# Last expert pair: gate before up, its rows added to the tokens through products with a slot-by-token weight matrix

**Profiler page.** One profiled execution on the slowest core, in us unless ns is written; L12 is line 12 of the kernel. 1 busy time (PEld: TensorE's weight loads), 2 busy tenths in 40 slices (PEclk: granted clock), 3 DMA queues, 4 the chain that ended last, 5 costly groups with the idle time before them and its releaser, 6 DMA issues.

```text
span 674.3 us, 7053 instructions
## 1 busy us (share of the span) xinstructions
PE 569.1 (84%) x2560; PEld 305.9 (45%) x2560; DVE 186.8 (28%) x544; ACT 142.3 (21%) x359; POOL 62.2 (9%) x86
## 2 busy tenths in 40 slices
PE   3899999999989999899998659998787887777810
PEld 2447457754667855655655434542222222222200
DVE  3100222245553241212546631210000001010137
ACT  4200222323332340223312112121111111011013
POOL 3000000000000000000000210211111111110016
PEclk9799999999998999999998759998888889798865
DMA  9997180200025000711100658999999999999554
GB/s 304 311 320 272 63 312 1 63 0 1 0 92 221 1 1 0 286 57 64 49 14 32 243 201 334 391 418 417 418 417 417 414 415 420 404 418 389 193 219 196
DMA packets 48045, 148.14 MB, mean 220 GB/s; under 512 B 9186, under 2 KB 21474, under 8 KB 39824
## 3 DMA queue, kind: packets, MB, share of 16 engines
q1 hardware_dynamic: 39048, 138.99, 53.3%
q0 software_dynamic: 4608, 8.40, 3.3%
q10 hardware_dynamic: 4360, 0.36, 0.6%
HBM read 139.31 MB, written 16.81 MB: 232 GB/s over the span
## 4 chain that ended last, share of the span: by engine, by line
PE 70%; DMA 17%; DVE 5%; issue 3%; POOL 2%; ACT 1%; SPq 1%; POOLq 0%; DVEq 0%; ACTq 0%
PE bank_P L799 17%; DMA ring<-in_w_up_dram 14%; PE bank_S L965 13%; PE bank_P L887 9%; PE bank_P L810 6%; PE bank_O L871 4%; PE bank_S L841 4%; PE bank_T L859 3%; PE bank_P L803 2%; PE bank_O L991 2%; PE bank_P L991 2%; PE bank_T L771 1%; PE bank_P L820 1%; PE bank_P L902 1%; PE bank_T L931 1%
## 5 line engine op out<-in xcount | busy, mean ns | idle before, releaser
L965 PE MATMUL bank_S<-ring,gb 128*64 128x512 f32 x480 | 123.2, 672 | 36.4 <-issue 20.7
L799 PE MATMUL bank_P<-hT,ring 128*128 128x512 f32 x256 | 124.8, 619 | 0.7 <-ACT hT L594 0.7
L965 PEld LDWEIGHTS bank_S<-ring,gb 128*64 128x64 f32 x480 | 39.3, 153 | 118.8 <-issue 118.8
L642 ACT ACTIVATE sc<-sc,negmax 128x128 f32<-128x128 f32 (+3 forms) x80 | 44.3, 554 | 113.2 <-DVE negmax L1212 113.2
L799 PEld LDWEIGHTS bank_P<-hT,ring 128*128 128x128 f32 x256 | 45.8, 196 | 47.4 <-issue 44.9
L887 PE MATMUL bank_P<-ring,vv 128*128 128x512 f32 x128 | 61.4, 612 | 1.9 <-ACT vv L594 1.9
L1212 DVE CUSTOM_DVE_ANT_0 sc<-bank_S,gb 128x128 f32<-128x128 f32 (+3 forms) x80 | 36.4, 489 | 91.8 <-PE bank_S L841 47.8
L871 PEld LDWEIGHTS bank_O<-vv,pt 128*128 128x128 f32 x320 | 45.8, 194 | 20.6 <-issue 15.8
L1346 DVE COPY sc<-bank_S 128x256 f32<-128x256 f32 x16 | 6.8, 424 | 150.6 <-PE bank_S L973 150.6
L810 PE MATMUL bank_P<-ring,hT 128*128 128x256 f32 x192 | 46.1, 384 | 0.0
L871 PE MATMUL bank_O<-vv,pt 128*128 128x64 f32 x320 | 43.8, 268 | 2.8 <-ACT pt L594 2.8
(11 more groups left out here) (157 smaller groups left out, 491.1 us busy)
## 6 DMA issues: line engine op xcount, KB each, us to landing
ring<-in_w_down_dram SPq DMA_DIRECT2D x32, 1024.0 KB, 22.3
ring<-in_w_gate_dram SPq DMA_DIRECT2D x30, 1024.0 KB, 14.1
ring<-in_w_up_dram SPq DMA_DIRECT2D x30, 1024.0 KB, 19.1
ring<-in_w_in_dram SPq DMA_DIRECT2D x11, 1024.0 KB, 14.1
ring<-in_w_out_dram SPq DMA_DIRECT2D x4, 1024.0 KB, 8.1
y_scratch<-junk SPq DMA_DIRECT2D x1, 4096.0 KB, 16.5
ring<-y_scratch SPq DMA_DIRECT2D x8, 512.0 KB, 7.0
gb<-table_scratch SPq DMA_DIRECT2D x3, 1024.0 KB, 6.1
```

The costliest lines, as they stand in the source:

```text
L642: act.activation(e, e, ACT.Exp, bias=negmax[:, t:t + 1], scale=-1.0, accum_out=lsum[:, t:t + 1]).then_inc(s_exp, 1)
L799: last = pe.matmul(o[:], w[:, step, (g % 2) * P:(g % 2 + 1) * P], hT[:, step, :], start=(step == 0), stop=(step == KC - 1))
L965: last = pe.matmul(half_of(sbank[j], z), x_of(c), gate_up(b)[:, c, :, :], start=(c == 0), stop=(c == KC - 1))
```

**Starting point.**

| | us |
|---|---|
| time, median of 3 runs | 677.46 |
| span of the profiled execution | 674.3 |
| TensorE busy | 569.1 (84%) |
| VectorE busy | 186.8 (28%) |
| ScalarE busy | 142.3 (21%) |
| GpSimd busy | 62.2 (9%) |
| chain that ended last: PE / DMA / DVE / POOL | 70% / 17% / 5% / 2% |
| bytes read and written in DRAM | 139.31 MB, 16.81 MB |

**Task.**

```python
def hier_moe(h, ...):                      # h: the 512 tokens after a norm
    g_idx = argmax(g_logits); g_w = g_prob[g_idx]            # one of 4 groups
    top_v, top_i = lax.top_k(e_logits, 2)                    # two of the 8 experts in it
    comb = g_w * softmax(top_v)
    combine = sum(one_hot(expert_id, 32) * comb, axis=1)     # tokens x 32
    for e in range(32):
        hid = silu(t @ w_gate[e]) * (t @ w_up[e])            # w_gate, w_up: 1024 x 256
        out = out + combine[:, e:e + 1] * (hid @ w_down[e])  # w_down: 256 x 1024
x = x + hier_moe(rmsnorm(x, ln2), ...)
return rmsnorm(x, ln_f)
```

**Change tried.** The loads of the last pair are issued in another order: down of pair 14, then both gates of pair 15, both ups, then down of pair 15; before, gate and up of both experts of pair 15 came ahead of down of pair 14. TensorE does down of pair 14 before gate of pair 15, then gate and up as separate products 256 columns wide, in two PSUM banks. The last pair's rows are not scattered any more. VectorE builds, early in the expert part, a matrix of tokens by slots that holds the combine weight where a token sits in a slot (`choice`); TensorE turns it, and eight products of it with `yrow` give the last pair's share for all tokens, which VectorE adds to `xo` from PSUM. The read-back of `y_scratch` is issued once the stores of pairs 0 to 14 have landed, into gate/up buffers 0 and 1. VectorE's weighted sums over the read-back come after its copy of pair 15's turned hidden rows. The output tiles move to ring chunks 8 and 11, and the branch's register is read earlier on two engines.

```diff
+        iota_c = sb("iota_c", [P, CAP], BF16)
...
+        wlast = sb("wlast", [P, 2, NT, 2])
...
-        ybuf = ring[:, 0:4, :].rearrange("p a b -> p (a b)").rearrange("p (i k n) -> p i k n", i=NT, k=2)
-        orow = ring[:, 4:6, :].rearrange("p a b -> p (a b)").rearrange("p (i n) -> p i n", i=NT)
+
+
+        ybuf = [ring[:, t, :].rearrange("p (k n) -> p k n", k=2) for t in (0, 1, 3, 4)]
+        orow = [ring[:, t, z * D:(z + 1) * D] for t in (8, 11) for z in range(2)]
+
+        choice = pt[:, 0, :].rearrange("p (i s) -> p i s", i=NT)
+        choiceT = pt[:, 1, :].rearrange("p (i t) -> p i t", i=NT)
+        last_bank = {(0, 0): "P0", (1, 0): "P1", (2, 0): "T0", (3, 0): "T1",
+                     (0, 1): "S0", (1, 1): "S1", (2, 1): "O0", (3, 1): "O1"}
+        last_order = [(0, 0), (1, 0), (0, 1), (1, 1), (2, 0), (2, 1), (3, 0), (3, 1)]
...
             last_it = E // 4 - 1
-            pair_gate_up(last_it, 1, 2 * last_it)
             pair_down(last_it, 0)
+            sp.wait_ge(s_gu, 2 * last_it)
+            for z in range(2):
+                load_gate_up(sp, E - 2 + z, 2 + z, (0,))
+            for z in range(2):
+                dst, src = expert_chunks(E - 2 + z, 2 + z)[1]
+                sp.dma_start(dst, src).then_inc(s_uplast[z], 16)
             pair_down(last_it, 1)
+
+            sp.wait_ge(s_yst[0], 16 * (PAIRS // 2))
+            sp.wait_ge(s_yst[1], 16 * (PAIRS // 2 - 1))
+            for i in range(NT):
+                for k in range(2):
+                    r0 = k * S + i * P
+                    sp.dma_start(ybuf[i][:, k, :], y_d[r0:r0 + P, :]).then_inc(s_yg[2 * i + k], 16)
+
             sp.wait_ge(s_crowd, 1)
-            sp.wait_ge(s_down, PAIRS)
             with sp.register("sp_crowd") as r:
...
                 with sp.If(sp.snap(r) > CAP):
+                    sp.wait_ge(s_down, PAIRS)
+                    sp.wait_ge(s_sum, 2 * NT)
...
-            for j in range(2):
-                sp.wait_ge(s_yst[j], 16 * (PAIRS // 2))
-            for i in range(NT):
-                for k in range(2):
-                    r0 = k * S + i * P
-                    sp.dma_start(ybuf[:, i, k], y_d[r0:r0 + P, :]).then_inc(s_yg[2 * i + k], 16)
...
-                sp.dma_start(out[0, i * P:(i + 1) * P, :], orow[:, i, :]).then_inc(s_out, 16)
+                sp.dma_start(out[0, i * P:(i + 1) * P, :], orow[i]).then_inc(s_out, 16)
...
+                      allow_small_or_imprecise_dtypes=True).then_inc(s_const, 1)
+            pool.iota(iota_c[:], [[1, CAP]], base=0, channel_multiplier=0,
                       allow_small_or_imprecise_dtypes=True).then_inc(s_const, 1)
...
-            for pair in range(PAIRS + 1):
+            for pair in range(PAIRS):
...
             pair_steps(1, 1)
+            act.wait_ge(s_crowd, 1)
+            r = ctx.enter_context(act.register("act_crowd"))
+            act.reg_load(r, crowd[0:1, 0:1])
+            crowded = act.snap(r) > CAP
             with act.Fori(2, E // 4 - 1, 1) as it:
...
             pair_steps(last_it, 0)
-            pair_steps(last_it, 1, last=True)
-            rows_out(last_it, 1)
...
+            rows_out(last_it, 0)
+            act.wait_ge(s_choiceT, 1)
+            act.activation(pt[:, 1, :], tbank[0][:], ACT.Copy).then_inc(s_chosen, 1)
+            act.wait_ge(s_gatelast, 1)
+            act.activation(gate_act[:, 1, :], sbank[1][:, 0:FE], ACT.Silu).then_inc(s_silu, 1)
+            act.wait_ge(s_yst[1], 16 * last_it)
+            act.wait_ge(s_dhalf, 1)
+            act.activation(yrow[:, 1, 0:512], obank[0][:], ACT.Copy).then_inc(s_ylast, 1)
+            act.wait_ge(s_down, PAIRS)
+            act.activation(yrow[:, 1, 512:1024], obank[1][:], ACT.Copy).then_inc(s_ylast, 1)
+
+            with act.If(crowded):
...
+                act.wait_ge(s_dacc, 2 * NT * E)
             for i in range(NT):
-                act.wait_ge(s_sum, 2 * i + 2)
+                act.wait_ge(s_fin, 2 * i + 2)
...
+                    act.activation(orow[i - 1], xo[:, i - 1, :], ACT.Copy, scale=rs[:, 2, i - 1:i]).then_inc(s_scaled, 1)
...
-            def down_products(it, j, first=False):
+            def gate_up_last(q):
+
+                pe.wait_ge(s_hidT, q)
+                pe.wait_ge(s_mx, 2 * q + 2)
+                for u in range(2):
+                    for z in range(2):
+                        if u:
+                            pe.wait_ge(s_uplast[z], 16)
+                        else:
+                            pe.wait_ge(s_wgu[2 + z], 32 * (E // 4 - 1) + 16)
+                    for c in range(KC):
+                        for z in range(2):
+                            last = pe.matmul(half_of(sbank[1 - u], z)[:, u * FE:(u + 1) * FE],
+                                             xgT[:, 8 + c, z * CAP:(z + 1) * CAP], gate_up(2 + z)[:, c, u, :],
+                                             start=(c == 0), stop=(c == KC - 1))
+                    last.then_inc(s_gu if u else s_gatelast, 1)
...
+                    if halves and half == 0:
+                        last.then_inc(s_dhalf, 1)
                 last.then_inc(s_down, 1)
...
             pe.wait_ge(s_tempty, T_N)
@@ -1020,17 +1069,30 @@
                     pair_steps(it, j)
             last_it = E // 4 - 1
             pair_steps(last_it, 0)
-            pair_steps(last_it, 1, last_pair=True)
+            turn_hidden(last_it, 0)
+            down_products(last_it, 0)
+
+            pe.wait_ge(s_choice, 1)
+            pe.wait_ge(s_mx, 2 * PAIRS - 1)
+            for i in range(NT):
+                last = pe.transpose(tbank[0][:, i * P:(i + 1) * P], choice[:, i, :], ident[:])
+            last.then_inc(s_choiceT, 1)
+            gate_up_last(PAIRS - 1)
             turn_hidden(last_it, 1)
-            down_products(last_it, 1)
-
+            down_products(last_it, 1, halves=True)
+            pe.wait_ge(s_chosen, 1)
+            pe.wait_ge(s_yd, PAIRS - 1)
+            pe.wait_ge(s_ya, PAIRS - 1)
+            for n, (i, half) in enumerate(last_order):
+                pe.wait_ge(s_ylast, half + 1)
+                pe.matmul(bank[last_bank[(i, half)]][:], choiceT[:, i, :], yrow[:, 1, half * 512:(half + 1) * 512],
+                          start=True, stop=True).then_inc(s_comb, 1)
...
-                    pe.wait_ge(s_ya, PAIRS)
+                    pe.wait_ge(s_fin, 2 * NT)
...
             pair_steps(1, 1)
-            with dve.Fori(2, E // 4, 1) as it:
+
+            mine = slice(E - 2, E)
+            link(dve.tensor_tensor(wlast[:, 0], oh[:, :, 0, mine], tw[:, :, 3:4].to_broadcast([P, NT, 2]), ALU.mult))
+            link(dve.tensor_tensor(wlast[:, 1], oh[:, :, 1, mine], tw[:, :, 4:5].to_broadcast([P, NT, 2]), ALU.mult))
+            link(dve.tensor_tensor(wlast[:, 0], wlast[:, 0], wlast[:, 1], ALU.add))
+            for z in range(2):
+                of_slot = choice[:, :, z * CAP:(z + 1) * CAP]
+                link(dve.tensor_tensor(of_slot, iota_c[:].unsqueeze(1).to_broadcast([P, NT, CAP]),
+                                       rank[:, :, E - 2 + z:E - 1 + z].to_broadcast([P, NT, CAP]), ALU.is_equal))
+                ins = dve.tensor_tensor(of_slot, of_slot, wlast[:, 0, :, z:z + 1].to_broadcast([P, NT, CAP]), ALU.mult)
+                if z == 0:
+                    link(ins)
+            ins.then_inc(s_choice, 1)
+            dve.wait_ge(s_crowd, 1)
+            r = ctx.enter_context(dve.register("dve_crowd"))
+            dve.reg_load(r, crowd[0:1, 0:1])
+            crowded = dve.snap(r) > CAP
+            with dve.Fori(2, E // 4 - 1, 1) as it:
                 for j in range(2):
                     pair_steps(it, j)
             last_it = E // 4 - 1
+            pair_steps(last_it, 0)
+            hidden_turned(last_it, 0)
+            rows_out(last_it, 0)
+            dve.wait_ge(s_silu, PAIRS)
+            dve.wait_ge(s_gu, PAIRS)
+            dve.tensor_tensor(hid[:, 1, :], gate_act[:, 1, :], sbank[0][:, FE:2 * FE], ALU.mult).then_inc(s_hid, 1)
             hidden_turned(last_it, 1)
-            rows_out(last_it, 1)
-
-            dve.wait_ge(s_crowd, 1)
-            with dve.register("dve_crowd") as r:
...
+
+            for n, (i, k) in enumerate(((0, 0), (1, 0), (0, 1), (1, 1), (2, 0), (3, 0), (2, 1), (3, 1))):
+                dve.wait_ge(s_yg[2 * i + k], 16)
+                if k:
+                    dve.wait_ge(s_sum, n - 1)
+                dve.scalar_tensor_tensor(out=xo[:, i, :], in0=ybuf[i][:, k, :], scalar=comb[:, i, k:k + 1],
+                                         in1=xo[:, i, :], op0=ALU.mult, op1=ALU.add).then_inc(s_sum, 1)
+            dve.wait_ge(s_sum, 2 * NT)
+            for i in range(NT):
+                for half in range(2):
+                    dve.wait_ge(s_comb, last_order.index((i, half)) + 1)
+                    x2 = xo[:, i, half * 512:(half + 1) * 512]
+                    dve.tensor_tensor(x2, bank[last_bank[(i, half)]][:], x2, ALU.add).then_inc(s_fin, 1)
+
+            with dve.If(crowded):
+                dve.wait_ge(s_fin, 2 * NT)
```

(81 more changed lines are left out.)

**Forecast.** One chain was taken to set the end: pair 15's gate, up, down, scatter, read-back, sums, norm. Starting GpSimd's chain 2.5 to 3.5 us earlier and shortening it 2 to 3 gave 5.5 us less: 672.0 us (667.5 to 676.0).

**After the run.** Run time went down by 0.67%.

The changed kernel takes 670.32 us, the median of 10 runs (667.88 to 673.67), beside 674.56 us for the kernel before on the same chip (10 runs, 672.89 to 677.64). The ratio is 0.9933, with a 95% interval of 0.9912 to 0.9955: 4.2 us less by the medians. By the page, GpSimd is busy for 4.7 us less (57.5 us, it was 62.2), TensorE for 3.9 us more (it was 569.1) and VectorE for 4.4 us more (it was 186.8). A profile's span is about 2 us shorter than the time of the same execution: 667.7 beside 669.85 us here. The span of 674.3 us before is therefore, as an estimate, an execution of about 676 us, which is not at the low end of the timed runs.

The account below looks back on a forecast made before the run.

Parts of the forecast that it names:

- two terms of the forecast: In the final norm: GpSimd's chain starts 2.5 to 3.5 us earlier, and runs another 2 to 3 us shorter; sum 5.5 us.
- VectorE adds from 638 and is done near 649 to 651: Weighted sums over the read-back issued near 634: eight of 1.35 us from 638, ending near 649 to 651.
- the first row tile is complete near 651.5 to 652.5, and the norm starts 2.5 to 3.5 us earlier: After sums and PSUM additions: first row tile complete near 651.5 to 652.5, was 654.86; GpSimd's chain starts 2.5 to 3.5 us earlier.
- GpSimd's chain is 2 to 3 us shorter: Final norm: with VectorE quieter and four tiles complete within about 6 us instead of 10, another 2 to 3 us less.
- The products: TensorE's eight new weight-matrix products: 0.92 us each, 7.4 us, ending near 649, hidden behind VectorE's sums.
- The last down product: Down of pair 15 on TensorE: ends about 2 us earlier, near 641.5, as one down load fewer precedes pair 15's gates.
- The rival named for the other side: 256-column products cost as much as 512-column ones, doubling gate and up's 8.78 us; end 3.5 us later, 681; slower: chance 0.09.

**Why the prediction was right, and where its steps missed.**

The prediction was 672.0 us (667.5 to 676.0), with faster as the likely outcome; the kernel took 670.32 us. The 672.0 stood on the 677.46 us of the first three runs of the kernel before, whose ten runs beside the changed kernel have a median of 674.56. Against that, 5.5 us less were forecast and 4.2 us less were measured. The mechanism was right, an earlier read-back. Of the two terms of the forecast one came out at nothing and the other larger than expected, so that the sum came so close is in part luck. Times counted "from the start" below are from the start of pair 14's gate and up.

**The main cause.** Before, the read-back of 4 MB waited for the scatter of the last pair; now it waits for that of the last pair but one, and that pair's down products run ahead of the last pair's gate. The read-back was issued 38.6 us from the start before and 26.6 us after, and the last weighted sum ended 11.5 us earlier (55.1, now 43.7). Two losses take most of this back: eight additions from PSUM stand behind the sums, so the last row tile was complete only 6.6 us earlier (48.6), and the final norm no longer overlaps the sums, so the end came 11.9 us after the last tile where it had been 9.1. That leaves 64.3 - 60.5 = 3.8 us in the trace. Neither half of the change gains alone. With the old order of the two pairs put back, and the products with the weight matrix kept, the read-back was issued at 33.6 us, 7.0 us later, the end came 6.4 us later, and the kernel took 678.34 us, 0.55% more than the kernel before (0.37 to 0.73%). With the new order alone, and the last pair scattered and read back as before, it took 676.05 us, 0.26% more (0.04 to 0.48%), though its trace ended 1.5 us earlier, and that difference stays unexplained.

**The step "VectorE adds from 638 and is done near 649 to 651"** was late by 3 to 5 us: on the clock of the kernel before, the first sum started at 642.3 (610.02 + 32.3) and the last ended at 653.7. Two terms were mis-sized. One is the landing of pair 14's scatter. The forecast names no time for it; a read-back issued near 634 leaves room for about the 3.21 us that the last scatter of the kernel before took on quiet queues. It took 6.93 us, and the read-back was issued at 636.7, 2.7 us late. The trace of the kernel before could have told: its four scatters ahead of the last two, among the weight loads, took 7.9 to 8.6 us. The other term is the first tile, which was to follow the issue in about 4 us and took 5.6 (3.5 us in the same kernel with another order of VectorE's work, where nothing in the edit accounts for the difference). Without pair 14's scatter the read-back was issued 3.1 us earlier, and the kernel took 667.67 us, 1.6 us less by the ratios to the kernel before and 2.7 us by the medians, a difference within the noise. The Trainium skill (DMA: Bandwidth & Descriptors, "Queues, rings and completion order") says that a DMA engine with work on several rings goes round them in turn, changing only at packet boundaries. The two landing times agree with that rule, but no run here shows the turns themselves.

**The step "the first row tile is complete near 651.5 to 652.5, and the norm starts 2.5 to 3.5 us earlier"** failed. It was complete 45.0 us from the start, where it had been 44.8: no earlier at all. On the clock of the kernel before that is 655.0 us, 2.5 to 3.5 us late, and the late sums of the step above account for it, since the forecast already had the additions behind all eight sums. What the forecast took as given is the larger cost: that order puts seven more sums, six of them of other tiles, between the first sum and the two additions that complete the first tile. With sums and additions done tile after tile, the first tile was complete at 35.9 us, the last one at 48.7 as before, and the kernel took 667.25 us, 1.13% less than the kernel before where the change as made gave 0.67%.

**The step "GpSimd's chain is 2 to 3 us shorter"** was too small, and this made up for a part of the one before. From the first complete row tile to the end it was 19.4 us and is 15.5 us, 3.9 us less. Its four row tiles are complete within 3.6 us (6 were expected, 10.3 it had been), and GpSimd was busy for 8.5 us instead of 12.4. How much each of the two gives was not separated. GpSimd's short times stand where VectorE adds from PSUM, the memory that TensorE writes its results to, or is idle: the first multiplication, 3.13 us beside weighted sums before, took 2.34 us while VectorE did nothing. The Trainium skill (SBUF — State Buffer, "SBUF: two separate sides") says that a VectorE operation with two inputs in SBUF and a GpSimd operation that reads SBUF lock each other out of one port pair. The traces agree: beside a weighted sum, whose two inputs lie in SBUF, the on-chip memory for operands, a GpSimd operation of 0.2 us took 1.05 (at 664.17 before), and beside additions, one input of which is in PSUM, it took 0.19 and 0.20. The one of 1.04 us at 661.69 us stands beside a final multiplication of VectorE, whose inputs lie in SBUF again and which itself took 3.28 us where the next took 1.28. Not every operation beside the sums is stretched: at 659.19 us before, one took 0.20 us at the boundary of two sums.

**The products were costed rightly.** Eight were put at 7.4 us and hidden behind the sums; they ran from 639.57 to 646.70 us, 7.1 us, and the additions waited for the sums and not for them. The additions were put at 0.7 us each and start 0.6 us apart.

**The last down product** was to end 2 us earlier, since the bytes ahead of the last pair's gates would fall by one down load. That reading of the order was wrong: the two down loads of pair 14, 2 MB, now stand in front of them, and the gates landed at 13.2 and 15.6 us from the start where they had landed at 4.3 and 9.3. It did no harm, since TensorE does down of pair 14 in that time and began gate without a wait, at 18.7 us. The last down product ended 1.3 us earlier: gate and up took 7.13 us at the full clock, where they had taken 8.78 at a granted clock that was 1.00 in a part and 0.50 in a part of it, but then TensorE waited 1.95 us. The trace names no releaser for that wait; the second of the last down weights, issued at 621.04, landed 14.7 us later, 0.2 us before the products began, and without pair 14's scatter the wait was 0.63 us. The rival named for the other side, products 256 columns wide as dear as those 512 wide, did not come about: 64 records took 7.13 us.

**What to carry to other kernels.**

What a shortened chain is worth is read at the point where the next stage takes over: here the sums ended 11.5 us earlier, but the norm starts with the first complete row tile, and that tile was no earlier. When a second source of partial results is added to a stage that feeds a pipeline, order the work by output tile, so that the stage behind can start, and take the landing time of a transfer from one that had the same neighbours on the queues: the trace of the kernel before held both, 3.2 and 4.1 us on quiet queues and 7.9 to 8.6 us among the weight loads.

**What the runs showed of the hardware.**

A scatter of 128 rows of 4 KB landed 3.2 to 4.1 us after its issue on quiet queues. Among weight loads it took 7.9 to 8.6 us in the kernel before, and 6.9 us in the changed kernel, where the queues moved 397 GB/s just after it was issued (627 to 629 us) and 25 GB/s just before it landed (633 to 634 us). Leaving it out also let the weights go ahead: TensorE's wait before the last down product fell from 1.95 to 0.63 us. GpSimd's one-column operations took 0.2 us or up to 1.3 us, and its power operation 0.55 or 1.4 to 1.6 us, the long values while VectorE combined two tiles in SBUF.
